# Channel statistics of the long convolution: summed on GpSimd in fp32, closed by TensorE at the end

### What is the reference?

```python
z = rms_norm(h, pre_norm_w) @ w_in + b_in
# head group A
xc = causal_depthwise_conv(x_lru, lru_conv_w, lru_conv_b)          # width 4
y_lru = rg_lru(xc, ...) * silu(g_lru)                              # gates, linear recurrence
# head group B
v = u[..., :D_CONF] * sigmoid(u[..., D_CONF:])
v = causal_depthwise_conv(v, dw_w, dw_b)                           # width 31, 1024 channels
mu = mean(v, axis=-1); var = mean(square(v - mu), axis=-1)         # over the channels
v = silu((v - mu) * rsqrt(var + EPS) * ln_w + ln_b)
y_conf = (v @ pw_w + pw_b) * silu(g_conf)
y = concatenate([y_lru, y_conf], axis=-1) @ w_out
out = x + rms_norm(y, post_norm_w)
```

### Which lines change?

Both statistics are kept as running fp32 sums `SUMS` (128 partitions x 4 groups x 2 x 128): after each chunk GpSimd adds `c` and ScalarE's square, which is now fp32 (`csq`). ScalarE's bf16 copy is gone. The 16 groups of four bf16 matmuls become one group of four fp32 matmuls against an fp32 block of ones, placed behind the third of the 16 gate projections. The first load of `w_out` is issued later, since `SUMS` takes its place. New semaphores `p_sum` and `v_o32` order this.

```diff
--- before.py
+++ after.py
...
@@ -185,7 +185,7 @@
         MSQ = place("msq", (128,), F32)
         RSTD = place("rstd", (128,), F32)
         cb0 = at[0]
-        CCB = [place("ccb%d" % i, (2, 512), BF16) for i in range(2)]
+        CSQ = [place("csq%d" % i, (4, 128), F32) for i in range(2)]
         iota_i = place("iota_i", (128,), I32, cb0)
         iota_b = place("iota_b", (128,), I32, cb0 + 512)
         iota_f = place("iota_f", (128,), F32, cb0 + 1024)
@@ -198,7 +198,8 @@
         dg40 = at[0]
         dg4 = place("dg4_", (32, 128), BF16)
         wx0 = at[0]
-        at[0] += 4096
+        SUMS = place("sums", (4, 2, 128), F32)
+        ONES32 = RSTD
 
         hnt0 = at[0]
         HNT = place("hnt", (KT, TO), BF16)
@@ -473,13 +474,13 @@
                                        rhs=VP[:, 4 * g4 + i, 4 - m:132 - m], start=(m == 0), stop=(m == 4))
                 ins.then_inc(S.t_c31, 1)
 
-            def stats(g4):
-
-                e.wait_ge(S.a_c2, g4 + 1)
+            def stats():
+
+                e.wait_ge(S.p_sum, 32)
+                e.wait_ge(S.v_o32, 1)
                 for i in range(4):
-                    ins = e.matmul(PSB[6][:, 0:256].rearrange("p (a b) -> p a b", a=2), lhsT=onesblk,
-                                   rhs=CCB[g4 % 2][:, :, 128 * i:128 * i + 128],
-                                   start=(g4 == 0 and i == 0), stop=(g4 == 15 and i == 3))
+                    ins = e.matmul(PSB[6][:, 0:256], lhsT=ONES32, rhs=SUMS[:, i, :, :].rearrange("p a b -> p (a b)"),
+                                   start=(i == 0), stop=(i == 3))
                 ins.then_inc(S.t_sq, 1)
 
             e.wait_ge(S.a_tr, 17)
@@ -500,8 +501,6 @@
                 if j > 0:
                     gates(True, j - 1, 1)
                 gate_g(j, 0)
-                if j > 0:
-                    stats(2 * j - 1)
                 conv31(2 * j)
                 gate_g(j, 1)
                 conv4(False, j, 0)
@@ -514,7 +513,6 @@
                 gates(False, j, 1)
                 xo(j, 1, 8, KT)
                 gates(False, j, 2)
-                stats(2 * j)
                 conv31(2 * j + 1)
 
             def turn_tokens(a):
@@ -560,9 +558,9 @@
                     conv4(True, 7, 0)
                     conv4(True, 7, 1)
                 elif m == 1:
-                    stats(15)
                     gates(True, 7, 0)
                 elif m == 2:
+                    stats()
                     gates(True, 7, 1)
                 if 6 <= m < 14:
                     turn_tokens(m - 6)
@@ -742,27 +740,25 @@
                 e.activation(out=YL[:, j, 512 * h:512 * h + 512], in_=PSB[(7 * j + 3 + h) % 3], func=AF.Silu,
                              bias=vcol("b_in", 8 + j)).then_inc(S.a_g, 1)
 
-            def casts(g4):
+            def csq(g4):
+
                 e.wait_ge(S.v_c, g4 + 1)
                 if g4 >= 2:
-                    e.wait_ge(S.t_sq, g4 - 1)
-                src = C[:, 4 * g4:4 * g4 + 4, :]
-                e.activation(out=CCB[g4 % 2][:, 0, :].rearrange("p (a b) -> p a b", a=4), in_=src, func=AF.Copy)
-                e.activation(out=CCB[g4 % 2][:, 1, :].rearrange("p (a b) -> p a b", a=4), in_=src,
-                             func=AF.Square).then_inc(S.a_c2, 1)
+                    e.wait_ge(S.p_sum, 2 * (g4 - 2) + 2)
+                e.activation(out=CSQ[g4 % 2], in_=C[:, 4 * g4:4 * g4 + 4, :], func=AF.Square).then_inc(S.a_c2, 1)
 
             e.wait_ge(S.v_set, 12)
             e.wait_ge(S.v_hb, 17)
             for j in range(8):
                 if j > 0:
-                    casts(2 * j - 1)
+                    csq(2 * j - 1)
                     decay(False, j - 1)
                     gate_r(True, j - 1, 0)
                     gate_i(True, j - 1, 0)
                     gate_r(True, j - 1, 1)
                     gate_i(True, j - 1, 1)
                     decay(True, j - 1)
-                casts(2 * j)
+                csq(2 * j)
                 if j > 0:
                     mult(False, j - 1)
                     mult(True, j - 1)
@@ -781,7 +777,7 @@
                 e.activation(out=YC[:, j, 512 * h:512 * h + 512], in_=PSB[GC_BANK[m % 4]], func=AF.Silu,
                              bias=vcol("b_in", 32 + j)).then_inc(S.a_gc, 1)
 
-            casts(15)
+            csq(15)
             gate_r(True, 7, 0)
             gate_i(True, 7, 0)
             silu_gc(0)
@@ -839,6 +835,8 @@
             e.wait_ge(S.v_set, 4)
             e.scalar_tensor_tensor(out=onesblk, in0=iota_g, scalar=0.5, in1=iota_h, op0=ALU.is_lt,
                                    op1=ALU.mult).then_inc(S.v_set, 1)
+            e.scalar_tensor_tensor(out=ONES32, in0=iota_g, scalar=0.5, in1=iota_h, op0=ALU.is_lt,
+                                   op1=ALU.mult).then_inc(S.v_o32, 1)
             e.memset(vcol("eps"), EPS).then_inc(S.v_set, 1)
             e.memset(vcol("qtr"), 0.25).then_inc(S.v_set, 1)
             e.memset(vcol("osq", 0, 56), 0.0).then_inc(S.v_set, 1)
@@ -1079,7 +1077,7 @@
             evac_c(15)
             evac_xc(True, 7, 0)
             evac_xc(True, 7, 1)
-            e.wait_ge(S.t_sq, 16)
+            e.wait_ge(S.t_sq, 1)
             e.tensor_scalar(out=MU, in0=PSB[6][:, 0:128], scalar1=1.0 / DC, scalar2=None, op0=ALU.mult).then_inc(S.v_mu, 1)
             e.wait_ge(S.v_mu, 1)
             e.tensor_tensor(out=MSQ, in0=MU, in1=MU, op=ALU.mult).then_inc(S.v_msq, 1)
@@ -1193,6 +1192,22 @@
                 e.wait_ge(S.v_xc, chain_n(own, j, t))
                 e.tensor_copy(out=(XCBO if own else XCBP)[:, t0:t0 + n],
                               in_=(XO if own else XP)[:, t0:t0 + n]).then_inc(S.p_xcb, 1)
+
+            def sums(g4):
+
+                if g4 == 0:
+                    e.wait_ge(S.v_c, 1)
+                    e.tensor_copy(out=SUMS[:, :, 0, :], in_=C[:, 0:4, :]).then_inc(S.p_sum, 1)
+                    e.wait_ge(S.a_c2, 1)
+                    e.tensor_copy(out=SUMS[:, :, 1, :], in_=CSQ[0]).then_inc(S.p_sum, 1)
+                else:
+                    e.wait_ge(S.v_c, g4 + 1)
+                    e.wait_ge(S.p_sum, 2 * g4)
+                    e.tensor_tensor(out=SUMS[:, :, 0, :], in0=SUMS[:, :, 0, :], in1=C[:, 4 * g4:4 * g4 + 4, :],
+                                    op=ALU.add).then_inc(S.p_sum, 1)
+                    e.wait_ge(S.a_c2, g4 + 1)
+                    e.tensor_tensor(out=SUMS[:, :, 1, :], in0=SUMS[:, :, 1, :], in1=CSQ[g4 % 2],
+                                    op=ALU.add).then_inc(S.p_sum, 1)
 
             def taps(g4):
                 if g4 >= 2:
@@ -1226,15 +1241,15 @@
                 if j > 0:
                     cast_xc(True, j - 1, 0)
                     cast_xc(True, j - 1, 1)
+                    sums(2 * j - 1)
                 if j < 7:
                     taps(2 * j + 2)
                 load_win(23 + 2 * j)
+                sums(2 * j)
                 cast_xc(False, j, 0)
                 cast_xc(False, j, 1)
                 cast_xc(False, j, 2)
                 load_win(22 + 2 * j)
-                if j == 2:
-                    load_wout(0)
                 if j < 7:
                     taps(2 * j + 3)
             e.wait_ge(S.t_xp, 24)
@@ -1242,10 +1257,12 @@
                 e.dma_start(out=PW[ci], in_=pw_d[ci * 128:(ci + 1) * 128, :]).then_inc(S.d_pw, 16)
 
             cast_xc(True, 7, 0)
+            sums(15)
             cast_xc(True, 7, 1)
             load_win(38)
             load_win(39)
-            e.wait_ge(S.t_sq, 16)
+            e.wait_ge(S.t_sq, 1)
+            load_wout(0)
             load_wout(1)
             e.wait_ge(S.t_cv, 40)
             load_wout(2)
```

More of the change, by code:

```diff
@@ L28 @@
 SEMS = (
-    "v_on t_t1 t_t2 v_t1 v_t2 v_one d_vd2 v_xo d_dg4 d_wout0 d_wout1 d_wout2 d_wout3 d_dg0 d_dg1 t_np v_np v_row d_x0 d_x1 d_x2 d_x3 d_vecs d_flag d_npre d_wga d_wgx "
+    "p_sum v_o32 v_on t_t1 t_t2 v_t1 v_t2 v_one d_vd2 v_xo d_dg4 d_wout0 d_wout1 d_wout2 d_wout3 d_dg0 d_dg1 t_np v_np v_row d_x0 d_x1 d_x2 d_x3 d_vecs d_flag d_npre d_wga d_wgx "
     "d_win0 d_win1 d_win2 d_win3 d_win4 d_win5 d_pw d_npost d_xe0 d_xe1 d_out0 d_out1 "
```

### What does the profiler show before the change?

How to read it: one execution, slowest core, us unless ns; L and a number is a source line. 1 busy time by engine, 2 the same in 40 slices (tenths; PEclk the granted TensorE clock), 3 DMA queues, 4 the chain that set the end, 5 groups by cost and what they waited for, 6 DMA issues and landing times.

```text
span 632.0 us, 10993 instructions; the slowest of 8 cores (626.2 to 632.0 us)
## 1 busy us (share of the span) xinstructions
PE 584.8 (93%) x3871; PEld 322.8 (51%) x3928; DVE 319.0 (50%) x467; ACT 302.2 (48%) x466; POOL 85.6 (14%) x129
## 2 busy tenths in 40 slices
PE   4689798499999999999999999999999999999995
PEld 2677644155555655555555555554555444444442
DVE  4356473251122465757483839397725724343453
ACT  3257576152113666666757484845996003212121
POOL 1100110000101131413131313162120000000000
PEclk9999999699999999999999999999999999999998
DMA  7996399977499544455353535149999501533342
GB/s 183 247 252 212 134 191 233 217 135 115 76 187 171 89 75 77 75 109 90 63 101 57 105 61 104 30 81 169 165 172 176 201 1 55 212 133 134 133 172 95
DMA packets 30406, 83.56 MB, mean 132 GB/s; under 512 B 11249, under 2 KB 11377, under 8 KB 26993
## 3 DMA queue, kind: packets, MB, share of 16 engines
q0 software_dynamic: 11952, 43.52, 40.6%
q1 hardware_dynamic: 18402, 39.34, 20.0%
HBM read 115.82 MB, written 10.55 MB: 200 GB/s over the span
## 4 chain that ended last, share of the span: by engine, by line
PE 66%; DMA 13%; DVE 8%; ACT 7%; issue 5%; DVEq 0%; POOL 0%; SPq 0%; ACTq 0%; POOLq 0%
PE ps L319 33%; PE ps L591 17%; DMA xs<-xo 7%; DMA win<-w_in_r 6%; PE ps L582 4%; PE ps L471 3%; DVE ip L1011 3%; PE ps L444 2%; ACT L738 1%; DVE ip L1006 1%; DVE xmp L991 1%; ACT xmp L738 1%; PE ps L310 1%; ACT rp L733 1%; PE ps L480 1%
## 5 line engine op out<-in xcount | busy, mean ns | idle before, releaser
L319 PE MATMUL ps<-hnt,win 128*128 128x512 bf16 (+2 forms) x1579 | 291.3, 339 | 20.3 <-DMA win<-w_in_r 12.8
L319 PEld LDWEIGHTS ps<-hnt,win 128*128 128x128 bf16 x1616 | 141.6, 100 | 146.8 <-issue 24.6
L821 ACT ACTIVATE jk<-ps 128x512 bf16<-128x512 f32 x32 | 19.1, 596 | 108.9 <-PE ps L591 108.7
L319 PE MATMUL ps<-hntp,win 128*128 128x32 bf16 (+2 forms) x640 | 67.8, 257 | 2.8 <-DVE hntp L869 2.4
L591 PE MATMUL ps<-wout,yl 128*128 128x512 bf16 x251 | 59.6, 379 | 0.3
L591 PE MATMUL ps<-wout,yc 128*128 128x512 bf16 x250 | 59.5, 379 | 0.3
L319 PEld LDWEIGHTS ps<-hntp,win 128*128 128x128 bf16 x640 | 44.5, 97 | 23.0 <-issue 3.0
L1186 POOL DMA_DIRECT2D win<-w_in_r x40 | 21.4, 536 | 224.1 <-PE ps L319 192.1
L1154 DVE TENSOR_TENSOR outt<-ps,npost 128x512 f32<-128x512 f32 x32 | 22.0, 690 | 44.8 <-ACT jk L821 44.7
L621 ACT ACTIVATE jk<-xs 128x2048 bf16<-128x2048 f32 (+1 forms) x17 | 32.4, 1905 | 22.8 <-DMA xs<-xo 15.2
L863 DVE SCALAR_TENSOR_TENSOR hnb<-xs,vecs,npre 128x2048 bf16<-128x2048 f32 (+1 forms) x17 | 40.0, 2351 | 1.8
(11 more groups left out here) (120 smaller groups left out, 665.6 us busy)
## 6 DMA issues: line engine op xcount, KB each, us to landing
win<-w_in_r POOLq DMA_DIRECT2D x40, 512.0 KB, 7.9
dg<-taps POOLq DMA_DIRECT2D x16, 640.0 KB, 7.8
xs<-xo SPq DMA_DIRECT2D x8, 1024.0 KB, 11.8
xs<-xp SPq DMA_DIRECT2D x8, 1024.0 KB, 10.7
wout<-w_out POOLq DMA_DIRECT2D x16, 512.0 KB, 14.8
xe<-xo SPq DMA_DIRECT2D x8, 1024.0 KB, 5.4
out<-outt SPq DMA_DIRECT2D x32, 256.0 KB, 2.3
vd<-v SPq DMA_DIRECT2D x8, 264.0 KB, 10.4
```

What stands on the lines that cost most here:

```text
L319: ins = e.matmul(out, lhsT=WIN[q % NWIN][:, k, :], rhs=rhs(k), start=(k == 0), stop=(k == KT - 1))
L821: e.activation(out=JK2, in_=PSB[(i % 2) * 4 + dsl], func=AF.Square, accum_out=OSQ[i][:, dsl:dsl + 1]).then_inc(S.a_osq, 1)
```

### How long did it take before?

| what | value |
|---|---|
| time, median of 3 runs | 633.14 us (632.57 to 633.25) |
| the profiled execution, its own time | 633.56 us |
| its span, slowest core (core 4) | 632.0 us (all cores 626.2 to 632.0) |
| TensorE busy over the span | 584.8 us (93%) |
| VectorE, ScalarE, GpSimd busy | 319.0, 302.2, 85.6 us |
| TensorE, VectorE, ScalarE, GpSimd busy in one round, 339.90 to 370.40 | 29.56, 19.24, 19.47, 7.58 us of 30.50 |
| GpSimd cast of `xcbo`, 128x512, x16 | mean 617 ns |
| GpSimd cast of `xcbp`, 128x346 or 348, x24 | mean 1291 ns |
| VectorE centring of `c`, 128x1024 fp32 | median 1218 ns |
| VectorE gate product L999, 128x512 | 690 ns |
| first reading of the statistics' sum (`mu`, L1083) starts at | 429.44 us |

### Faster or slower?

The kernel now needs 2.0% more time.

The change made the kernel slower. It took 645.84 us (median of 4, 645.18 to 646.72) against 633.19 us of the kernel before; the ratio is 1.0196, with a 95% interval of 1.0182 to 1.0210. The profiled execution took 645.79 us, its slowest core's span was 644.2 us (all cores 637.2 to 644.2).

What follows compares the result with a forecast made beforehand. TensorE was taken to bound the eight rounds (29.56 of 30.50 us busy in one). Removed 6.6 and 5.3 us, added 5.0 and 3.4 us: -3.5 us, so 629.6 us, between 624.5 and 635.0; faster 0.68.

Steps and rivals of the forecast that it cites:

- What is removed: Rounds: fifteen statistics groups of 0.44 us on TensorE, 6.6 us; ScalarE's copy and waits, about 0.75 us a round, 5.3 us.
- What the adds cost: GpSimd's two adds per chunk, 1.2 us each, beside an injection after even chunks: gates delayed 0.7 us a round, 5 us.
- The row that misled: GpSimd's casts before the gates: read as 1.45 us each for 348 columns, more than twice 0.62 us undisturbed for 512.
- The end: Behind the third gate projection: sums close near 433, fp32 matmuls up to 1.8 us, first normalisation 441.5; TensorE loses 3.4 us.
- The strongest way to the other side: Adds slowed threefold beside VectorE, gates wait 0.9 us a round longer, seven rounds lose 6.3 us: 635.9 us; slower 0.22.

### Why was the prediction wrong?

It forecast 629.6 us, within 624.5 to 635.0 us, and faster at 0.68. The kernel took 645.84 us, slower by 12.7 us, outside the range and on the other side. The main cause: two fp32 adds of GpSimd a round, those of the even one of its two chunks, ran beside VectorE's injection (the product that feeds the recurrence, of two fp32 tensors in SBUF), and held it up, from 1.24 us to 3.93 us (3.65 to 3.97), in each of seven rounds. With these same adds done one round later, the kernel took 627.49 us instead of 645.84 us, and the injection 1.24 us; with these adds alone put into the kernel before, it took 649.28 us instead of 634.27 us. In all, of the 12.24 us by which the seventh gate projection behind the rounds came later, the held injection made some 18.4 us and the end 3.25 us, and the removed work gave back what is left, some 9.4 us.

- **What is removed: near, somewhat less.** It said that fifteen groups of statistics matmuls (0.44 us each) and ScalarE's copy with the waits behind it (about 0.75 us a round) would give 6.6 and 5.3 us, together some 1.6 us a round. With the even chunks' adds moved away, a round took 29.16 us instead of 30.56 us, 1.40 us less. It left out that TensorE would reach another wait earlier: it now waits some 0.47 us a round for GpSimd's cast `xcbo`, 2.9 us in all, where it waited for nothing before.
- **What the adds cost: the step that failed.** It said that an injection runs beside the even chunks' adds and that the adds might be slowed there, and charged 0.7 us a round, 5 us in all, as a delay of the gates behind GpSimd's casts, without a working for the 0.7. It let GpSimd alone be the one that suffers. The trace shows the reverse: the adds kept their 1.28 us, and VectorE's injection became 2.7 us longer; a round lost 2.63 us by it. GpSimd even had 1.93 us idle before its casts. The net of a round was thus 31.79 us, 1.23 us more than before, where 0.9 us less was forecast; up to the last chunk the kernel lost 9.0 us instead of winning 6.9 us.
- **The row that misled.** It read two of GpSimd's casts `xcbp`, of 348 and 346 columns, merged into one row of 2.89 us, as 1.45 us each and as slowed more than twofold. Apart, the 348-column casts take 0.48 us and the 346-column casts 1.70 us on average, because both of a round's 346-column casts run beside VectorE: one takes 2.4 us beside the scan, the other 1.34 us beside the second injection. In the kernel before:

```profile
L1194 POOL CAST xcbp<-xmp 128x346 bf16<-128x346 f32 x16 | 27.1, 1697 | 11.2 <-DVE xmp L991 11.1
L1194 POOL CAST xcbp<-xmp 128x348 bf16<-128x348 f32 x8 | 3.8, 479 | 16.3 <-DVE xmp L991 16.3
```

```profile
351.17 2.35 DVE L1011 TENSOR_TENSOR_SCAN ip<-rp,ip 128x1024 f32<-128x1024 f32 x1
...
354.90 1.22 DVE L1006 TENSOR_TENSOR io<-io,xmo 128x1024 f32<-128x1024 f32 x1
...
355.11 1.34 POOL L1194 CAST xcbp<-xmp 128x346 bf16<-128x346 f32 x1 [1.32 <-DVE xmp L991]
```

The two casts of 2.89 us end at 353.79 us, 0.27 us behind the scan, and the last one at 356.45 us, 0.33 us behind the injection. That reads as standing still until VectorE is done, not as a slower pace. Read so, the profile of before already said that one of the two engines stands while the other runs; which one was open, and it should have been priced both ways. VectorE was on the chain to TensorE's gate matmuls, which waited 0.33 us for it already: there was no slack.

- **What blocks what.** The Trainium skill's "SBUF — State Buffer", in "Who interferes with whom", says that a VectorE instruction with two SBUF inputs contends with a GpSimd instruction that reads SBUF. The traces agree: 1.24 us alone, 3.93 us beside the adds, and 2.03 us beside copies of one input. The same page of the Trainium skill, in "SBUF: two separate sides", says that whichever starts first has the shared ports for its whole instruction. The records here don't bear that out plainly: the injection's record started at 352.55 us and the add's at 352.87 us, and it was the injection that stood; with adds of 16 columns and the same 0.32 us between the starts, the add stood instead (1.00 us against 0.21 us).
- **The waits and semaphores were not it.** With the even chunks' adds cut to 16 columns and every wait kept, the kernel took 628.18 us.
- **GpSimd's load was not it either.** The kernel with the adds moved one round later has GpSimd busier (127.3 against 124.2 us) and is 18.35 us faster. Held long enough, GpSimd does cost time: with four copies in place of the two adds, the injection took only 2.03 us, but two of the copies stood beside VectorE's instructions (1.45 and 2.43 us instead of 0.62), the casts came late, TensorE waited 2.03 us for them, and the kernel took 641.90 us.
- **The end: right.** It forecast 3.4 us for closing the sums behind the third gate projection with fp32 matmuls; 3.25 us were lost between the last chunk and the seventh projection. Its own figures for the first normalisation, 441.5 us instead of 437.67, make 3.8 us; it didn't say why it charged 3.4. With the closing matmuls one projection earlier the kernel took 643.53 us, 2.3 us less, and that stretch was 2.34 us shorter.
- **The strongest way to the other side was named, with the wrong victim and size.** It gave 636 us for adds slowed threefold beside VectorE, with 0.9 us a round more at the gates. That doesn't follow from its own figures: two adds of three times 1.2 us would end at 355.8 us, 4.9 us behind the 350.90 us at which the casts started. The adds were not slowed at all.

### What carries over to other kernels?

Before work goes to GpSimd, list the VectorE instructions that will run beside it and have two inputs in SBUF; price both outcomes, GpSimd standing for their length and VectorE standing for the length of all GpSimd instructions that follow each other without a gap. That GpSimd is busy for only 14% of the span says nothing about where the free time lies: here the same adds cost 18 us at one place and next to nothing at another, where they ran into instructions off the chain. So placed, the change would have paid: 627.49 us against 633.86 us of the kernel before. And take groups apart by form before a mean, or a merged row, goes into a sum.

### What did the runs show of the hardware?

- GpSimd's fp32 add of 128x512 from SBUF took 1.27 us, its copy 0.62 us, and the add of 128x16 0.21 us when it stood alone. The Trainium skill, "GPSIMD Engine Reference", "Elementwise — side-by-side cycle accounting", gives 4497 ns for the fp32 add of 2,048 elements; a quarter of that, 1.12 us as an estimate, is near what the traces show.
- The engine that stands does so outright. Beside two adds in a row (2.49 us together) the injection was 2.69 us longer; beside one copy of 0.62 us with a gap behind it, 0.79 us longer, and then the next copy stood (1.45 us). Between the two adds VectorE did not get in, between the copies it did; the copies have a gap of 0.13 us between them and one input in place of two, and no run parts these.
- What counted was when GpSimd ended, not when the injection's record began: it began 0.32 us ahead of the first add (3.93 us), 0.05 us ahead (3.65 us) or, with the adds alone, 0.20 us behind it (3.40 us), and in all three it ended 1.11 to 1.12 us behind the second add, nearly its whole undisturbed 1.24 us. Behind the one copy it was 1.10 us.
- VectorE's scan of 128x1024 was never lengthened: 2342 ns before and after, and about 2.3 us beside a copy, which stood for it (2.43 us instead of 0.62 us). What decides which of the two goes first is not settled by these runs; the order of the recorded starts doesn't decide it: at the same 0.32 us between them, the add of 512 columns kept its length and the add of 16 columns stood.
- Four fp32 matmuls of 128x256 are recorded as eight, and took 1.73 us in the chain against 0.44 us for four in bf16.
